# Reordering the attention steps within a slot: values, logits and the weight transposes' evictions

## The diff under test

The order of the attention steps in the slot changes on three engines; every step, operand and semaphore stays. On TensorE logits move from the third part to the second and values from the second part, three units behind, to the third, two units behind. On ScalarE the copy wh, and on VectorE the rest wl, move from the third part to the second: on ScalarE ahead of the exp to weights, on VectorE behind the min.

```diff
--- before.py
+++ after.py
@@ -1718,12 +1718,12 @@
                     transposes(u(2))
 
             def part1(u):
-                if u(3) is not None and units[u(3)].members:
-                    values(u(3))
-
-            def part2(u):
                 if u(-1) is not None:
                     logits(u(-1))
+
+            def part2(u):
+                if u(2) is not None and units[u(2)].members:
+                    values(u(2))
 
             weave(plan, ranges, Streams(dense()), (part0, part1, part2))
 
@@ -1848,12 +1848,12 @@
                     softplus(u(0))
 
             def part1(u):
+                if u(2) is not None:
+                    transposed(u(2))
                 if u(1) is not None:
                     weights(u(1))
 
             def part2(u):
-                if u(2) is not None:
-                    transposed(u(2))
                 if u(3) is not None and units[u(3)].last and units[u(3)].members:
                     output(u(3))
                 if u(-1) is not None:
```

## What the kernel has to compute

```python
def sb_block(q, q_pos, k, v, k_pos):
    z = jnp.einsum('bqhd,bkhd->bhqk', q, k) * SB_HD ** -0.5
    mask = (k_pos[None, :] < q_pos[:, None])[None, None]
    log_beta = jax.nn.log_sigmoid(z)
    l = jnp.where(mask, jax.nn.log_sigmoid(-z), 0.0)
    c = lax.cumsum(l, axis=3, reverse=True) - l
    w = jnp.where(mask, jnp.exp(log_beta + c), 0.0)
    return jnp.einsum('bhqk,bkhd->bqhd', w, v)

# finish():
    h = x + mix @ w_out
    u = rmsnorm(h, norm2_g).astype(x.dtype) @ w_up
    return h + jnp.square(jax.nn.relu(u)) @ w_down
```

## Baseline

| | |
|---|---|
| median of 3 runs | 3284.01 us (3282.11 to 3286.47) |
| the profiled execution | 3282.11 us, span 3280.3 us |
| PE busy | 3020.0 us (92%) |
| DVE busy | 1915.7 us (58%) |
| ACT busy | 1866.6 us (57%) |
| POOL busy | 1106.3 us (34%) |
| second phase's attention | from about 856 to 2949 us |

### Its profile

How to read it: one execution, slowest core, us unless ns; L and a number is a source line. 1 busy time by engine, 2 the same in 40 slices (tenths; PEclk the granted TensorE clock), 3 DMA queues, 4 the chain that set the end, 5 groups by cost and what they waited for, 6 DMA issues and landing times. The chain is left out here.

```text
span 3280.3 us, 47143 instructions
## 1 busy us (share of the span) xinstructions
PE 3020.0 (92%) x17166; PEld 2551.5 (78%) x17166; DVE 1915.7 (58%) x3481; ACT 1866.6 (57%) x3441; POOL 1106.3 (34%) x642
## 2 busy tenths in 40 slices
PE   8999999999588879999998898998999999999999
PEld 6878787877477779777778877777788777778998
DVE  3655646556456656666665766766657666653333
ACT  4444344343567757666665766776657666653443
POOL 0322414124145553323233222222233232234565
PEclk9999999999699999999999999999999999999999
DMA  6664746435635553332323333232233333333443
GB/s 201 183 199 145 214 124 199 130 121 146 207 124 175 164 167 101 117 114 87 103 94 102 106 119 94 82 97 78 97 122 126 135 100 106 113 106 116 132 139 118
DMA packets 316072, 426.65 MB, mean 130 GB/s; under 512 B 18290, under 2 KB 227203, under 8 KB 314819
## 3 DMA queue, kind: packets, MB, share of 16 engines
q1 hardware_dynamic: 315842, 423.64, 40.9%
HBM read 355.03 MB, written 68.55 MB: 129 GB/s over the span
## 5 line engine op out<-in xcount | busy, mean ns | idle before, releaser
L2009 POOL TENSOR_TENSOR st_ul<-st_ur,st_uh 128x1024 fp32r<-128x1024 f32 x180 | 429.1, 2405 | 829.2 <-ACT st_uh L1796 829.2
L2016 POOL TENSOR_TENSOR st_dl<-st_dr,st_dh 128x1024 fp32r<-128x1024 f32 x180 | 430.7, 2414 | 693.4 <-ACT st_dh L1806 693.4
L1980 DVE TENSOR_TENSOR st_ya<-st_ya,st_dp 128x512 f32<-128x512 f32 x544 | 365.5, 682 | 132.6 <-PE st_dp L1697 129.6
L1890 DVE TENSOR_TENSOR_SCAN st_g<-st_z,st_g,st_a 128x511 f32<-128x511 f32 (+2 forms) x336 | 369.4, 1099 | 0.6
L1967 DVE TENSOR_TENSOR st_tl<-st_dp,st_th 128x512 fp32r<-128x512 f32 (+2 forms) x168 | 96.8, 576 | 429.8 <-ACT st_dp L1844 429.7
L1569 PE MATMUL st_tp<-st_idt,st_g 128*128 128x128 f32 x1128 | 189.4, 284 | 171.8 <-DVE st_wl L1902 171.2
L1697 PE MATMUL st_dp<-st_dh,st_tl 128*128 128x512 f32 x1020 | 339.4, 405 | 0.0
L1697 PE MATMUL st_dp<-st_dl,st_th 128*128 128x512 f32 x1020 | 339.1, 405 | 0.0
L1697 PE MATMUL st_dp<-st_dh,st_th 128*128 128x512 f32 x1020 | 338.2, 405 | 0.0
L536 PE MATMUL fr_pj<-fr_wl,fr_xh 128*128 128x512 f32 x816 | 332.7, 408 | 0.0
L536 PE MATMUL fr_pj<-fr_wh,fr_xh 128*128 128x512 f32 x816 | 325.9, 399 | 4.2 <-DVE fr_xl L846 4.2
(11 more groups left out here) (174 smaller groups left out, 6181.1 us busy)
## 6 DMA issues: line engine op xcount, KB each, us to landing
st_ur<-in_w_up SPq DMA_DIRECT2D x75, 1024.0 KB, 5.2
st_dr<-in_w_down SPq DMA_DIRECT2D x75, 1024.0 KB, 4.9
fr_wr<-in_w_in SPq DMA_DIRECT2D x96, 512.0 KB, 4.6
st_v<-v_split SPq DMA_DIRECT2D x72, 256.0 KB, 5.2
v_split<-fr_vs SPq DMA_DIRECT2D x21, 512.0 KB, 3.5
st_ur<-in_w_out SPq DMA_DIRECT2D x10, 1024.0 KB, 5.1
st_dr<-in_w_out SPq DMA_DIRECT2D x10, 1024.0 KB, 5.3
fr_xb<-in_x SPq DMA_DIRECT2D x17, 512.0 KB, 4.5
```

The source lines that it names most:

```text
L1890: ins = dve.tensor_tensor_scan(g[:, u % 2, n - 2::-1], z[:, u % 2, n - 1:0:-1], a[:, u % 2, n - 2::-1], g[:, u % 2, n - 1:n], ALU.add, ALU ...
L1980: dve.tensor_tensor(part, part, dp[:, k % BANKS], ALU.add).then_inc(s_fd, 1)
L2009: pool.tensor_tensor(ul[:, c], ur[:, c], raw(uh[:, c]), ALU.subtract).then_inc(s_ul, 1)
L2016: pool.tensor_tensor(dl[:, k], dr[:, k], raw(dh[:, k]), ALU.subtract).then_inc(s_dl, 1)
```

## On the chip

New time over old: 1.0164, so slower.

The changed kernel took 3338.03 us (3334.32 to 3340.36, 4 runs) against 3283.32 us, a ratio of 1.0164 (95% interval 1.0146 to 1.0181): 55 us slower, where 3187 us was forecast.

The account below looks back on a forecast made before the run. TensorE's transposes waiting for wl, 171 us, were taken to be on the path that sets the end. Less 6, 45, 20 and 5 us staying or new, about 95 to 100 us go: 3284 becomes 3187 us, 3125 to 3245 eight times in ten.

Parts of the forecast that it names:

- The wait for units with values: TensorE's transposes waiting for wl, units with values: partly moves to the values; of 86 us, 45 were taken to stay.
- the wait of the transposes would go nearly whole: TensorE's transposes waiting for wl, units without values: some 80 of 86 us were to go.
- the sum: Whole kernel: 171 us of waits less 6, 45, 20 and 5, about 95 to 100 us gained, 3284 to 3187.
- ScalarE's idle time: ScalarE idle for values (111.5 us) and logits (153.6 us), so late to wh; most of both was to go.
- The output of the job before: Eight sample jobs: first values need this output, made in the same third behind a scan; about 3 us each, 20 in all.
- The other side: Values waiting for wl on every second unit, 168 times about 1.3 us: 218 us, time 3351 us; slower had chance 0.08.

## Afterwards

### Why the prediction was wrong

The forecast was 3187 us; the kernel took 3338 us.

**The main cause.** The change puts the values matmuls one third of a slot behind the parts of ScalarE and VectorE that make their operands, the copy wh and the rest wl, where they had stood two thirds of a slot behind. TensorE then waited 138.4 us at the values, against 1.5 us before. With this one step put back, so that the values stand a whole slot behind, the kernel took 3198.68 us. So the step costs 139 us and outweighs all that the rest of the change gains. The steps one after the other: 3284.55 us before; 3179.42 us with the copies wh and wl one third earlier (105 us gained); 3198.68 us with the logits earlier too (19 us lost); 3338.03 us with the values earlier (139 us lost).

**The wait for units with values was mis-sized, and this is the step that failed.** The prediction split the transposes' 171.2 us into two equal halves of 86 us, by units with and without values. For those with values it saw that the distance to the next reader of wl stays one third of a slot, only that this reader is now the values. It still let the wait fall from 86 to 45 us and gave no reason. In the trace of the kernel before, 113.7 us stood behind units with values (176 of the 336) and 57.5 us behind the others; and the 113.7 us became 138.4 us. An equal distance gave no smaller wait. Where the carry could not be held, it gave about an equal one: the waits for wl of units with values were 85 us in the kernel before and 94 us in the changed one.

**Another instruction stood in the same distance.** This is what the rest of the rise goes with. On VectorE, wl had followed a stretch of dense work and now follows the min and the carry, an instruction of one element per partition. The carry takes 0.16 us, but 71 of 200 took over 1 us in the changed kernel, up to 2242 ns, each of them while GpSimd made a weight rest, the low half of a split weight of the dense work. Such a carry stood right ahead of wl in 112 of the 178 us of stalls; wh was ready and the carry still ran in 64 us of them. Written with one tensor input the carry took 212 to 219 ns always and the changed kernel 3239.65 us; with the two-input carry put behind wl it took 3237.76 us. The sign of it was in the trace before: the carry had 160 ns in the middle and 2243 ns at most. The Trainium skill, SBUF — State Buffer, "Who interferes with whom", says that a VectorE instruction with two SBUF inputs contends with a GpSimd instruction that reads SBUF, and that the one issued later is blocked. The traces agree: all 71 long carries overlapped a rest and ended within 20 ns of the end of one, and none of 200 was long once it had one tensor input.

**That the wait of the transposes would go nearly whole came out only in direction.** It fell from 171.2 to 39.2 us, where 6 us were forecast. All of the 39.2 us stand behind units without values: twice the distance took their wait from 57.5 to 39.2 us, not to nothing. The rest of the fall is no gain, as behind the other units the values now wait for wl ahead of the transposes. With the copies alone moved, which doubles the transposes' distance for all units, 85.6 us of the 171.2 us stayed.

**That GpSimd holds up the carry is not the whole.** This hold also cost the kernel before 62 us (3221.02 us with the one-input carry). Without it the change is worth 3239.65 - 3221.02 = 19 us to the bad, with it 55: some 36 us of the loss go with the hold, and 19 us are there without it. Early values cost 3239.65 - 3144.81 = 95 us even without held carries.

**The clock was left out of the sum.** Waits for wl rose by only 5 us, idle time by 22 us, yet the kernel got 55 us slower. The mean granted clock fell from 0.969 to 0.960, which takes up to 32 us of span, and 27 us if only the time is counted in which TensorE worked at the low level. Stalls of transposes and values over 2 us rose from 26 to 35. Behind 900 us the clock fell to 1.2 GHz 25 times before and 35 times after; at 17 and 26 of these falls a stall of the attention of over 2 us was going on or had ended shortly before (8 us at most). One is that of 4.04 us, behind which TensorE worked for some 6 us at 1.2 GHz. Where the stalls got shorter, (1 - mean clock) x span went down with them, from 134 to 77 us with the values put back. So longer stalls went with more time at the low clock than nearly equal waits in shorter ones. The Trainium skill, TensorE: Matmul & The Clock Gate, "What's actually happening", has the same two levels, 1.2 GHz for an idle array and 2.4 GHz for a busy one, and the traces agree. That long stalls caused every fall is not shown; 8 falls before and 9 after had no such stall near them. The remaining 17 us of new idle time are many small waits, none of them above 4 us in total.

**ScalarE's idle time was not what mattered.** The prediction took ScalarE's waits for values and logits as what makes wh late. They went from 111.5 us to none and from 153.6 to 53.1 us, but the part of TensorE's stalls in which wh was missing was only 43 us before and 27 us after. Earlier logits also have a price: they wait for the scan, 14.1 us against 1.8 us. The measured cost of the step is 19 us; what makes up the remainder beyond these 12 us is open.

**The output of the job before** was priced at 20 us for the sample jobs. It was 3.8 us in two waits.

**The other side was named at the right place, for a reason that was a small part, and with too small a chance.** The prediction's strongest way to a slower kernel was this wait at the values, 218 us and 3351 us in time, with a chance of 0.08. The wait came, at 138.4 us. Its reason, bursts of ScalarE on every second unit (168 were counted, there are 176 with values), is seen in 21 of these us, in which wh was missing; in 57 us VectorE was at other work and in 60 us wl itself ran. That 3351 us lies near the measured 3338 us is partly luck: a wait put 80 us too high stands there for the clock and for the transposes' wait that stayed.

### What to carry to other kernels

When steps of an in-order engine are moved, slack is counted from the instruction that makes the operand, with all that now stands ahead of it on its engine at its longest, not its median: a line whose maximum is 14 times its median, as the carry's here, asks for a look at what holds it. A distance that stays the same is no ground for a smaller wait. A move that gives one consumer more slack by taking it from another is best tried in its parts: here the copies alone gained 105 us, and the move of the values, which read them, gave back 139 us. Compare the granted clock as well as the waits: nearly equal total waits in longer pieces went with some 30 us of clock here.

### What was not expected of the hardware

An instruction of VectorE over one element per partition took up to 2243 ns in place of 160 ns when both tensor inputs lay in SBUF and GpSimd was at a 128x1024 subtraction; as a tensor_scalar, with the second operand as a per-partition scalar, it took 212 to 219 ns in all of 200. That exchange alone, 54 ns more on a carry that isn't held, took 62 us off the kernel before and 98 us off the changed one.
